# One chunk earlier for the transposes of the hidden rows, an earlier start for the weight loads, and `silu` ahead of a copy, in a hybrid RG-LRU, retention and expert-choice MoE step

## The chip, the cores and the metric

The kernel runs on one core of one Trainium2 chip. The metric is the device time of the whole program in microseconds. Of a core, five engines appear here: TensorE (PE in the profile; its weight loads are a row of their own, PEld), VectorE (DVE), ScalarE (ACT), GpSimd (POOL) and SyncE (SP), which issues most transfers. Each engine runs its own instructions in the order in which they are written, and waits on semaphores for the others.

## The reference

The reference is one inference step of a block with two request groups, 512 latent tokens and 128 context tokens, model width 1024. After a mixer (a bidirectional RG-LRU beside bidirectional retention), each group goes through an expert-choice SwiGLU layer with 16 experts; each expert picks its best 64 latent and 16 context tokens, 80 rows in all:

```python
probs = jax.nn.softmax((h @ router_w).astype(jnp.float32), axis=-1)
gate, idx = lax.top_k(jnp.swapaxes(probs, 1, 2), cap)
xs = h[b_idx, idx]
hid = jax.nn.silu(jnp.einsum('becd,edf->becf', xs, wg)) * jnp.einsum('becd,edf->becf', xs, wu)
ye = jnp.einsum('becf,efd->becd', hid, wd) * gate[..., None].astype(h.dtype)
return jnp.zeros_like(h).at[b_idx, idx].add(ye)
```

`wg` and `wu` are 1024 x 2048 per expert, `wd` is 2048 x 1024, all in float32. A residual, norms and adaLN modulation stand around it. The outputs are both groups' tokens and the new context states.

## The kernel before, in words

Everything up to the expert layer takes about the first 530 us; the change concerns what follows. The 16 experts are worked through one after another. An expert's weights, 24 MB, come in 24 chunks of 1 MB (128 partitions x 2048 numbers), through a ring of eight landing places (`raw` and part of `arena`). Precision comes from splitting: for each chunk ScalarE writes `w_hi`, a rounded copy (line 279), VectorE writes `w_lo = raw - w_hi` (line 285), and TensorE multiplies with both (lines 947, 948 and 951 for gate and up, 961, 962 and 965 for down): eight matmuls that need `w_hi`, then four that need `w_lo`. ScalarE and VectorE work three chunks ahead of TensorE: at step i they split chunk i + 3, into three buffers, and ScalarE may do so once TensorE has finished chunk i (semaphore `w_used`).

The order of a body, the loop's unit, is written out: 24 steps that begin in the middle of one expert and end in the middle of the next. In short names, where g is gate, u is up, d is down, the digit after it is the block, and p the part of it:

- steps 0 to 3: g1p0 to g1p3 of this expert
- steps 4 to 7: d0p0, d0p1, d1p0, d1p1
- steps 8 to 11: u1p0 to u1p3
- steps 12 to 15: g0p0 to g0p3 of the next expert
- steps 16 to 19: d2p0, d2p1, d3p0, d3p1 of this expert
- steps 20 to 23: u0p0 to u0p3 of the next expert

The last expert's body (`last`) has no next expert and only 16 steps: g1, u1, d0, d1, d2, d3. The first expert's g0 and u0 stand ahead of the loop (`FIRST_CHUNKS`). So there are 15 full bodies and the last one.

After a gate block ScalarE applies `silu` to its two halves (`silu`, line 619); after the up block VectorE multiplies (`hidden`, line 1390), which gives two quarters of `hid`. Each quarter is then turned: TensorE transposes it into bank 6 (`hid_T`, line 974, four small matmuls), ScalarE copies that to the rounded `act_hi` (`hidT_hi`, line 623), and VectorE writes the remainder `act_lo` (`hidT_lo`, line 1394). I call the four quarters' turns T0 to T3. A transpose waits for its own quarter of `hid` and, but for T0, for the `act_lo` of the quarter before, since they share bank 6. Quarters 0 and 1 are written at step 23 of the body before, 2 and 3 at step 11. Behind which chunk each turn is done, on all three engines alike, is the table in `turn_after`, lines 248 to 252.

At steps 5 and 9 the next expert's 80 rows are taken in as well, one half each: they are gathered by an indirect transfer of GpSimd (`gather_rows`, line 1476) into `xg`, transposed (line 937), scaled and shifted by VectorE (lines 1373 and 1377, `gathered`), rounded by ScalarE (line 612) and split by VectorE (line 1383).

SyncE issues the weight loads, each when its landing place is free (`load`, line 269). Ahead of the loop's first load it waits, at line 357, for the first gather to have landed (`xg_in`), among others. The table of the picked tokens, `slot_tok`, is written at line 1362, with the semaphore `tok_rd`; the first gather is issued on it.

Of the kernel before, what the change touches and what calls it, by code (L numbers as in the profile page):

```python
# [54 lines left out]
N_BODY = N_EXP + 8  # L55
# [16 lines left out]
def build(nc, x_ctx, x_lat, vectors, state_ret, ada_w, ada_b, norm_mix_post, norm_ffn_post, w_in, lru_wa, lru_wi,  # L72
# [27 lines left out]
    def region(at, *shape):  # L100
# [94 lines left out]
    h2_ps, h2_act, h2_dve, lg_ps, lg_sub, lg_exp, pr_rd, pt_ps, sl_rd, sl_ps, tok_rd, fz = map(sem, (  # L195
        "h2_ps", "h2_act", "h2_dve", "logits_ps", "logits_less_max", "logits_exp", "probs_ready", "probsT_ps",
        "slots_ready", "slots_ps", "slot_tokens_ready", "zeros_ready"))
    xn2_out, xg_in = sem("xn2_rows_out"), sem("gathered_rows_in")
# [18 lines left out]
    def prologue_source(n):  # L217
        if n < N_WIN:
            return block_cols(aw, ADA_FIRST[n // 2], n % 2)
        if n < N_MID:  # L220
            return block_cols(wi, WIN[(n - N_WIN) // 2], n % 2)
        if n < N_GATES:
            return block_cols(aw, ADA_MID[(n - N_MID) // 2], n % 2)
        if n < N_WOUT:
            return block_cols(aw, ADA_GATES[(n - N_GATES) // 2], n % 2)
        return block_cols(wo, (n - N_WOUT) // 2, n % 2)

    def expert_source(e, kind, b, part):

        if kind == "d":  # L230
            w = exp_down[bass.ds(e, 1), b * 512:(b + 1) * 512, :].rearrange("o (p j) n -> p (o j) n", p=P)
            return w[:, 2 * part:2 * part + 2, :]
        w = {"g": exp_gate, "u": exp_up}[kind]
        w = w[bass.ds(e, 1), :, b * D:(b + 1) * D].rearrange("o (k p) n -> p (o k) n", p=P)
        return w[:, 2 * part:2 * part + 2, :]

    def body_chunks(last):

        if last:
            order = [("g", 1, 0), ("u", 1, 0), ("d", 0, 0), ("d", 1, 0), ("d", 2, 0), ("d", 3, 0)]  # L240
        else:
            order = [("g", 1, 0), ("d", 0, 0), ("d", 1, 0), ("u", 1, 0), ("g", 0, 1), ("d", 2, 0), ("d", 3, 0), ("u", 0, 1)]
        return [(kind, b, part, nxt) for kind, b, nxt in order for part in range(2 if kind == "d" else 4)]
# [3 lines left out]

    def turn_after(last, kind, b, part):

        at = {("g", 1, 1): 0, ("g", 1, 3): 1}  # L250
        at.update({("d", 0, 1): 2, ("d", 1, 1): 3} if last else {("g", 0, 1): 2, ("g", 0, 3): 3})
        return at.get((kind, b, part))

    def chunk_view(buf, n, cols):
# [2 lines left out]
    def landed(n):  # L257

        return ring[n % RAW] if n < N_RING else ring[RING_SLOT[(n - N_RING) % RING]]


    def load(sp_e, n, e, src, cols):
        before = n - RAW if n < N_RING + RAW - 1 else n - RING
        slot = n % RAW if n < N_RING else RING_SLOT[(n - N_RING) % RING]
        if n >= RAW:
            if n < N_EXP + RAW:
                sp_e.wait_ge(lo_pool, before + 1)
            sp_e.wait_ge(lo_dve, e * PER_E + (before + 1))
        sp_e.dma_start(landed(n).rearrange("p (k n) -> p k n", n=cols), src).then_inc(raw_in[slot], 16)

    def split_hi(act, n, e=0):
        if n < N_RING:
            act.wait_ge(raw_in[n % RAW], 16 * (n // RAW + 1))
        else:
            slot, turn = RING_SLOT[(n - N_RING) % RING], (n - N_RING) // RING + 1
            act.wait_ge(raw_in[slot], e * (16 * PER_E // RING) + 16 * (turn + (N_RING // RAW if slot < RAW else 0)))
        if n >= WS:
            act.wait_ge(w_used, e * PER_E + (n - WS + 1))
        nc.scalar.copy(w_hi[:, n % WS, :], landed(n)).then_inc(hi_done, 1)  # L279
# [13 lines left out]
    def used(eng, n, e=0):  # L293

        eng.wait_ge(w_used, e * PER_E + (n + 1))
# [28 lines left out]
    @block.sync  # L324
    def _(sync):
        for n in range(N_EXP):
            load(sync, n, 0, prologue_source(n), 512)
            if n == N_WIN + 6:

                sync.wait_ge(gw_0, 2)  # L330
                for kind, w in ((0, lru_wa), (1, lru_wi)):
                    for par_h in range(2):
                        at = slice(64 * par_h, 64 * par_h + 64)
                        for d in range(2):
                            heads = w[d, par_h::2].rearrange("h i j -> i h j")
                            for i in range(2):
                                sync.dma_start(gw[i][at, :, kind, d, at], heads[:, 2 * i:2 * i + 2, :]).then_inc(gw_in, 16)
        for i, (kind, b, part) in enumerate(FIRST_CHUNKS[:-1]):
            load(sync, N_EXP + i, 0, expert_source(0, kind, b, part), D)
        sync.wait_ge(fz, 1)  # L340
        for t in range(TILES):
            sync.dma_start(f_rows[t * P:(t + 1) * P, :], zeros).then_inc(f_zero, 16)
        for t in range(TILES):
            sync.wait_ge(xn2_rd, t + 1)
            sync.dma_start(xn2_rows[t * P:(t + 1) * P, :], xn2[:, t, :]).then_inc(xn2_out, 16)

        sync.wait_ge(xn2_out, 16 * TILES)
        sync.wait_ge(h2_ps, 2 * TILES)
        kind, b, part = FIRST_CHUNKS[-1]
        load(sync, N_EXP + len(FIRST_CHUNKS) - 1, 0, expert_source(0, kind, b, part), D)  # L350

        def body(e, last):
            for i, (kind, b, part, nxt) in enumerate(body_chunks(last)):
                load(sync, N_BODY + i, e, expert_source(e + nxt, kind, b, part), D)


        sync.wait_ge(xg_in, 16)
        sync.wait_ge(f_zero, 16 * TILES)
        sync.wait_ge(x1_sq, TILES)
        sync.wait_ge(x1_rd, TILES)  # L360
        with sync.Fori(0, LAST) as e:
            sync.compute_val(e * (FF * D) * 4)
            body(e, False)
        body(LAST, True)

        sync.wait_ge(lo_dve, LAST * PER_E + N_BODY + 9)
        sync.dma_start(ffn_post, norm_ffn_post.partition_broadcast(P)).then_inc(post_in, 16)
        sync.wait_ge(gr_ev, 8)
        sync.wait_ge(f_add, 16 * NEXP)
        for t in range(TILES):  # L370
            sync.dma_start(facc[:, t, :], f_rows[t * P:(t + 1) * P, :]).then_inc(f_in[t], 16)

        sync.wait_ge(out_lru, 16)
        sync.wait_ge(out_ret, 16 * 2 * HEADS)
        sync.wait_ge(out_y, 16 * TILES)
# [3 lines left out]
    def _(act):  # L379
# [230 lines left out]
        def gathered_half(e, pr2, hf):  # L610
            act.wait_ge(xs_f, 2 * e + (hf + 1))
            nc.scalar.copy(xs[pr2][0][:, 4 * hf:4 * hf + 4, :], xs_tmp[:, hf, :].rearrange("p (k s) -> p k s", k=4)).then_inc(xs_h, 1)  # L612
# [4 lines left out]
        def silu(n, e, b):  # L617
            used(act, n, e)
            nc.scalar.activation(sgl[0:SLOTS, b % 2, :], psum[b % 2][0:SLOTS, :], ACT.Silu).then_inc(sl_ev, 1)

        def hidT_hi(e, b):
            act.wait_ge(ht_ps, 4 * e + (b + 1))
            nc.scalar.copy(hidT[b % 2][0], psum[6][:, 0:4 * SLOTS]).then_inc(ht_hi, 1)
# [8 lines left out]
        def body(e, pr2, last):  # L632
            chunks = body_chunks(last)
            for i, (kind, b, part, nxt) in enumerate(chunks):
                if not last and i in (5, 9):
                    gathered_half(e + 1, 1 - pr2, i // 9)
                if not last or i + WS < len(chunks):
                    split_hi(act, N_BODY + i + WS, e)
                turn = turn_after(last, kind, b, part)
                if turn is not None:  # L640
                    hidT_hi(e, turn)
                if kind == "g" and part == 3:
                    silu(N_BODY + i, e, 2 * b)
                    silu(N_BODY + i, e, 2 * b + 1)
                if kind == "d" and b == 3 and part == 1:
                    used(act, N_BODY + i, e)
                    act.wait_ge(gate_rd, e + 1)
                    if not isinstance(e, int) or e:
                        act.wait_ge(f_add, 16 * e)
                    for hf in range(2):  # L650
                        nc.scalar.activation(ye[0:SLOTS, hf * 512:(hf + 1) * 512], psum[4 + hf][0:SLOTS, :], ACT.Copy,  # L651
                                             scale=gate[0:SLOTS, :]).then_inc(ye_rd, 1)

        body(0, 0, False)
        body(1, 1, False)
        with act.Fori(2, LAST - 1, 2) as e:
            body(e, 0, False)
# [911 lines left out]
```

## Time and profile before

| | us |
|---|---|
| median of three runs | 1702.56 |
| the three runs | 1706.05, 1702.56, 1702.18 |
| the profiled execution, its own time | 1706.05 |
| its span, first to last instruction | 1704.2 |
| TensorE busy | 1551.0 |
| VectorE busy | 1271.9 |
| ScalarE busy | 999.6 |

The profiled execution is the first of the three runs. Times in the rows count from the start of its span. A row of a timeline names the start, the duration, the engine, the line, the operation with the tiles it writes and reads, how many were merged, and in brackets the idle time ahead of it with what ended it. The ends of matmuls are modelled, so the next one can start before the end shown.

### The profile page before, as it was taken

To read this page: it belongs to the slowest core of one execution; us is meant where nothing else is said; L and a number is where in the kernel's file an instruction comes from. 1 tells how busy PE (TensorE), PEld (TensorE's weight loads), DVE (VectorE), ACT (ScalarE), POOL (GpSimd) and SP (SyncE) were. 2 spreads that over 40 slices of the span, in tenths; PEclk is the share of its full clock that TensorE was granted. 3 is DMA by queue.
4 is the path that set the end of the run, shared out by engine and by line. 5 is a ranking of instruction groups with operands and counts; after the bars stand their busy time and mean duration, and the time that the engine had idled before them with its cause. 6 is when DMAs were issued, how large, how long until landed. Compare 5 with 4: busy or idle time off the path is not lost.

```text
span 1704.2 us, 19435 instructions
## 1 busy us (share of the span) xinstructions
PE 1551.0 (91%) x7025; PEld 1057.6 (62%) x7025; DVE 1271.9 (75%) x1133; ACT 999.6 (59%) x813; POOL 197.8 (12%) x100
## 2 busy tenths in 40 slices
PE   5699989778984999999999999999999999999991
PEld 2588766554872666666666666666666666666661
DVE  4615555675266888888988889888888888888883
ACT  6223435224241777776776767777677776777761
POOL 5421321126000000000000000000000000000000
PEclk9799999888956999999999999999999999999995
DMA  9311111348126999999999999999999999999953
GB/s 349 115 50 51 59 52 62 101 139 311 61 79 239 347 362 365 377 355 383 353 367 385 358 374 356 359 388 355 367 372 352 387 357 364 369 353 388 358 240 131
DMA packets 123637, 476.73 MB, mean 280 GB/s; under 512 B 11470, under 2 KB 13770, under 8 KB 107212
## 3 DMA queue, kind: packets, MB, share of 16 engines
q1 hardware_dynamic: 113792, 453.54, 71.6%
q0 software_dynamic: 3072, 10.49, 2.5%
q10 hardware_dynamic: 6732, 12.15, 2.0%
q8 instruction: 26, 0.43, 0.1%
q14 instruction: 15, 0.12, 0.0%
HBM read 462.51 MB, written 13.64 MB: 279 GB/s over the span
## 4 chain that ended last, share of the span: by engine, by line
PE 52%; DVE 21%; issue 12%; ACT 10%; DMA 2%; POOL 1%; ACTq 0%; SPq 0%; DVEq 0%; POOLq 0%
DVE w_lo L285 11%; PE bank L951 7%; PE bank L947 7%; PE bank L948 7%; ACT w_hi L279 7%; PE bank L961 4%; PE bank L965 4%; PE bank L962 4%; PE bank L317 4%; PE bank L316 4%; PE bank L318 4%; DMA raw<-in_ada_w 1%; PE bank L974 1%; DVE arena L1377 1%; DVE arena L1390 1%
## 5 line engine op out<-in xcount | busy, mean ns | idle before, releaser
L285 DVE TENSOR_TENSOR w_lo<-raw,w_hi 128x2048 fp32r<-128x2048 f32 (+1 forms) x235 | 518.3, 2211 | 225.7 <-ACT w_hi L279 225.7
L279 ACT CAST w_hi<-raw 128x2048 fp32r<-128x2048 f32 x235 | 445.7, 1910 | 214.3 <-PE bank L951 67.3
L285 DVE TENSOR_TENSOR w_lo<-arena,w_hi 128x2048 fp32r<-128x2048 f32 x189 | 426.9, 2285 | 52.7 <-ACT w_hi L279 52.7
L947 PE MATMUL bank<-w_hi,act_lo 128*80 128x512 f32 x1024 | 406.4, 397 | 2.6 <-DVE act_lo L1383 2.3
L279 ACT CAST w_hi<-arena 128x2048 fp32r<-128x2048 f32 x189 | 358.0, 1910 | 80.8 <-PE bank L951 79.8
L948 PE MATMUL bank<-w_hi,act_hi 128*80 128x512 f32 x1024 | 402.6, 393 | 0.0
L951 PE MATMUL bank<-w_lo,act_hi 128*80 128x512 f32 x1024 | 280.4, 395 | 3.7 <-DVE w_lo L285 3.7
L947 PEld LDWEIGHTS bank<-w_hi,act_lo 128*80 128x80 f32 x1024 | 153.5, 150 | 89.8 <-ACT w_hi L279 6.9
L951 PEld LDWEIGHTS bank<-w_lo,act_hi 128*80 128x80 f32 x1024 | 150.6, 148 | 94.1 <-DVE w_lo L285 10.8
L961 PE MATMUL bank<-w_hi,act_lo 128*80 128x512 f32 x512 | 204.1, 399 | 0.0
L962 PE MATMUL bank<-w_hi,act_hi 128*80 128x512 f32 x512 | 201.5, 393 | 0.0
L948 PEld LDWEIGHTS bank<-w_hi,act_hi 128*80 128x80 f32 x1024 | 152.0, 148 | 79.5 <-issue 0.5
L1487 POOL DMA_INDIRECT f_rows<-arena,slot_tok x16 | 26.8, 1673 | 1075.0 <-ACT arena L651 1075.0
L965 PE MATMUL bank<-w_lo,act_hi 128*80 128x512 f32 x512 | 139.6, 394 | 0.0
L285 POOL TENSOR_TENSOR w_lo<-raw,w_hi 128x512 fp32r<-128x512 f32 x40 | 102.0, 2559 | 280.5 <-ACT w_hi L279 280.5
L965 PEld LDWEIGHTS bank<-w_lo,act_hi 128*80 128x80 f32 x512 | 76.0, 148 | 43.0 <-issue 0.7
L961 PEld LDWEIGHTS bank<-w_hi,act_lo 128*80 128x80 f32 x512 | 77.6, 152 | 39.4 <-issue 1.1
L612 ACT CAST act_hi<-arena 128x320 fp32r<-128x320 f32 x32 | 14.7, 461 | 146.4 <-DVE arena L1377 146.4
L962 PEld LDWEIGHTS bank<-w_hi,act_hi 128*80 128x80 f32 x512 | 76.1, 149 | 38.4 <-issue 0.4
L316 PE MATMUL bank<-act_lo,w_hi 128*128 128x512 f32 (+1 forms) x256 | 88.8, 347 | 2.4 <-DVE arena L1105 2.4
L317 PE MATMUL bank<-act_hi,w_lo 128*128 128x512 f32 (+1 forms) x256 | 87.8, 343 | 0.0
L318 PE MATMUL bank<-act_hi,w_hi 128*128 128x512 f32 (+1 forms) x256 | 87.3, 341 | 0.0
(206 smaller groups left out, 1533.2 us busy)
## 6 DMA issues: line engine op xcount, KB each, us to landing
raw<-in_exp_up SPq DMA_DIRECT2D x66, 1024.0 KB, 6.7
raw<-in_exp_gate SPq DMA_DIRECT2D x65, 1024.0 KB, 9.0
raw<-in_exp_down SPq DMA_DIRECT2D x64, 1024.0 KB, 8.2
arena<-in_exp_down SPq DMA_DIRECT2D x64, 1024.0 KB, 7.1
arena<-in_exp_gate SPq DMA_DIRECT2D x63, 1024.0 KB, 8.9
arena<-in_exp_up SPq DMA_DIRECT2D x62, 1024.0 KB, 9.9
raw<-in_ada_w SPq DMA_DIRECT2D x24, 1024.0 KB, 5.7
raw<-in_w_in SPq DMA_DIRECT2D x12, 1024.0 KB, 5.0
```

Source lines behind the costliest of these rows:

```text
L279: nc.scalar.copy(w_hi[:, n % WS, :], landed(n)).then_inc(hi_done, 1)
L285: ops.tensor_tensor(w_lo[:, n % WS, at], landed(n)[:, at], w_hi[:, n % WS, at], ALU.subtract).then_inc(done, 1)
L316: nc.tensor.matmul(out, lh, rl, start=start, stop=False, **kw)
L317: nc.tensor.matmul(out, ll, rh, start=False, stop=False, **kw)
L318: return nc.tensor.matmul(out, lh, rh, start=False, stop=stop, **kw)
L947: mm(dst, x[1][:, kk, :], wh[:, j, at], start=(kk == 0), stop=False)
L948: mm(dst, x[0][:, kk, :], wh[:, j, at], start=False, stop=False)
L951: last = mm(dst, x[0][:, kk, :], wl[:, j, at], start=False, stop=(kk == 7))
L961: mm(psum[4 + q][0:SLOTS, :], x[1], wh[:, j, at], start=(b == 0 and half == 0 and j == 0), stop=False)
L962: mm(psum[4 + q][0:SLOTS, :], x[0], wh[:, j, at], start=False, stop=False)
L965: last = mm(psum[4 + q][0:SLOTS, :], x[0], wl[:, j, q * 512:(q + 1) * 512], start=False, stop=(b == 3 and half == 1 and j == 1))
L1487: nc.gpsimd.indirect_dma_start(f_rows[:, :], bass.IndirectOffsetOnAxis(ap=slot_tok[0:SLOTS, e:e + 1], axis=0), ye[0:SLOTS, :], None, compu ...
```

## The change

Three edits. The table of turns moves T0 and T1 from behind g1p1 and g1p3 to behind g1p0 and g1p2, and, in the full bodies, T2 and T3 from behind g0p1 and g0p3 to behind g0p0 and g0p2. SyncE waits for `tok_rd` in place of the first gather's `xg_in`. On ScalarE, in a step that has both, `silu` comes ahead of the copy of a turn.

```diff
 
     def turn_after(last, kind, b, part):
 
-        at = {("g", 1, 1): 0, ("g", 1, 3): 1}
-        at.update({("d", 0, 1): 2, ("d", 1, 1): 3} if last else {("g", 0, 1): 2, ("g", 0, 3): 3})
+        at = {("g", 1, 0): 0, ("g", 1, 2): 1}
+        at.update({("d", 0, 1): 2, ("d", 1, 1): 3} if last else {("g", 0, 0): 2, ("g", 0, 2): 3})
         return at.get((kind, b, part))
...
-        sync.wait_ge(xg_in, 16)
+        sync.wait_ge(tok_rd, 1)
         sync.wait_ge(f_zero, 16 * TILES)
...
                 if not last or i + WS < len(chunks):
                     split_hi(act, N_BODY + i + WS, e)
+                if kind == "g" and part == 3:
+                    silu(N_BODY + i, e, 2 * b)
+                    silu(N_BODY + i, e, 2 * b + 1)
                 turn = turn_after(last, kind, b, part)
                 if turn is not None:
                     hidT_hi(e, turn)
-                if kind == "g" and part == 3:
-                    silu(N_BODY + i, e, 2 * b)
-                    silu(N_BODY + i, e, 2 * b + 1)
```

On TensorE, in the middle of a full body, this is where T2 stands (line 974 is the transposes; the ten rows with a minus are the chunk g0p1):

```order
-L945 REGISTER_ALU
-L947 MATMUL bank<-w_hi,act_lo 80x512
-L948 MATMUL bank<-w_hi,act_hi 80x512
-L947 MATMUL bank<-w_hi,act_lo 80x512
-L948 MATMUL bank<-w_hi,act_hi 80x512
-L947 MATMUL bank<-w_hi,act_lo 80x512
-L948 MATMUL bank<-w_hi,act_hi 80x512
-L947 MATMUL bank<-w_hi,act_lo 80x512
-L948 MATMUL bank<-w_hi,act_hi 80x512
-L951 MATMUL bank<-w_lo,act_hi 80x512 x4
 L971 REGISTER_ALU
 L974 MATMUL bank<-const,arena 128x80 x4
```

The chunk g0p1 no longer stands ahead of T2 but behind it; T3 moves ahead of g0p3 in the same way.

On VectorE, from the second product of step 11 to the `act_lo` of T2, before:

```order
L1390 TENSOR_TENSOR arena<-bank,arena 80x512
L282 REGISTER_ALU
L285 TENSOR_TENSOR w_lo<-raw,w_hi 128x2048
L1421 ISA
L1421 COPY gate<-slots 80x1
L282 REGISTER_ALU
L285 TENSOR_TENSOR w_lo<-arena,w_hi 128x2048
L282 REGISTER_ALU
L285 TENSOR_TENSOR w_lo<-arena,w_hi 128x2048
L1394 TENSOR_TENSOR act_lo<-bank,act_hi 128x320
```

and in the changed kernel, at the same place:

```order
L1390 TENSOR_TENSOR arena<-bank,arena 80x512
L282 REGISTER_ALU
L285 TENSOR_TENSOR w_lo<-raw,w_hi 128x2048
L1421 ISA
L1421 COPY gate<-slots 80x1
L282 REGISTER_ALU
L285 TENSOR_TENSOR w_lo<-arena,w_hi 128x2048
L1394 TENSOR_TENSOR act_lo<-bank,act_hi 128x320
```

One weight split fewer stands ahead of T2's `act_lo`; the products of line 1390 keep their place.

On ScalarE, over steps 9 to 15 (line 279 is the weight copy, 623 the copy of a turn, 619 `silu`), before:

```order
L279 CAST w_hi<-raw 128x2048 x3
L279 CAST w_hi<-arena 128x2048 x2
L623 CAST act_hi<-bank 128x320
L279 CAST w_hi<-arena 128x2048 x2
L623 CAST act_hi<-bank 128x320
L619 ACTIVATE arena<-bank 80x512 x2
```

and in the changed kernel:

```order
L279 CAST w_hi<-raw 128x2048 x3
L279 CAST w_hi<-arena 128x2048
L623 CAST act_hi<-bank 128x320
L279 CAST w_hi<-arena 128x2048 x2
L623 CAST act_hi<-bank 128x320
L279 CAST w_hi<-arena 128x2048
L619 ACTIVATE arena<-bank 80x512 x2
```

Both copies of a turn stand one weight copy earlier, and the last of them no longer directly ahead of `silu`. The order of SyncE's and of GpSimd's instructions is unchanged; on SyncE another semaphore is waited for.

## Rows read from the trace of the kernel before

**Rows 1.** The page: busy time, share of the span and instructions of each engine.

```profile
PE 1551.0 (91%) x7025; PEld 1057.6 (62%) x7025; DVE 1271.9 (75%) x1133; ACT 999.6 (59%) x813; POOL 197.8 (12%) x100
```

**Rows 2.** Windows over the full bodies: busy us by engine, clock, DMA share, GB/s.

```profile
578.00:1633.00 1055.00, 1042.38 (x4679) 672.39 (x4678) 916.20 (x646) 755.88 (x541) 55.12 (x29) 1.00 0.99 367
```

**Rows 3.** Waits of TensorE, 575 to 1620 us: total, times, longest.

```profile
PE bank L974 <- DVE act_lo L1394: 8.6, 15, 0.6
PE bank L951 <- DVE w_lo L285: 3.7, 15, 0.3
```

**Rows 4.** Timeline of ScalarE: step 5 in the first and the fifteenth body.

```profile
583.33 0.46 ACT L612 CAST act_hi<-arena 128x320 fp32r<-128x320 f32 x1 [3.42 <-DVE arena L1377]
...
1568.23 0.46 ACT L612 CAST act_hi<-arena 128x320 fp32r<-128x320 f32 x1 [3.42 <-DVE arena L1377]
```

**Rows 5.** Timeline of TensorE, then one row of ScalarE: steps 12 to 16 of a body.

```profile
1020.07 0.46 PE L947 MATMUL bank<-w_hi,act_lo 128*80 128x512 f32 x1
...
1022.40 1.15 PE L951 MATMUL bank<-w_lo,act_hi 128*80 128x512 f32 x4 [0.25 <-DVE w_lo L285]
1023.39 0.39 PE L947 MATMUL bank<-w_hi,act_lo 128*80 128x512 f32 x1
...
1026.17 0.59 PE L974 MATMUL bank<-const,arena 80*128 80x80 f32 x4
1026.56 0.43 PE L947 MATMUL bank<-w_hi,act_lo 128*80 128x512 f32 x1
...
1031.21 1.09 PE L951 MATMUL bank<-w_lo,act_hi 128*80 128x512 f32 x4
1032.86 0.70 PE L974 MATMUL bank<-const,arena 80*128 80x80 f32 x4 [0.56 <-DVE act_lo L1394]
1033.37 0.43 PE L961 MATMUL bank<-w_hi,act_lo 128*80 128x512 f32 x1
...
1023.59 1.91 ACT L279 CAST w_hi<-arena 128x2048 fp32r<-128x2048 f32 x1
```

**Rows 6.** Timeline of VectorE: the same stretch.

```profile
1024.46 1.28 DVE L1390 TENSOR_TENSOR arena<-bank,arena 80x512 f32<-80x512 f32 x2
...
1027.92 4.48 DVE L285 TENSOR_TENSOR w_lo<-arena,w_hi 128x2048 fp32r<-128x2048 f32 x2
1032.33 0.48 DVE L1394 TENSOR_TENSOR act_lo<-bank,act_hi 128x320 fp32r<-128x320 f32 x1
```

**Rows 7.** Line 1390: durations in ns, min/median/max, first and last start.

```profile
L1390 DVE TENSOR_TENSOR arena<-bank,arena x64: 672/678/682, 565.0 to 1643.6; 80x512 f32<-80x512 f32 x64
```

**Rows 8.** Timelines of VectorE and TensorE: step 0 of the next body.

```profile
1057.15 1.28 DVE L1390 TENSOR_TENSOR arena<-bank,arena 80x512 f32<-80x512 f32 x2
...
1057.41 1.08 PE L951 MATMUL bank<-w_lo,act_hi 128*80 128x512 f32 x4
```

**Rows 9.** Timelines of ScalarE and TensorE: steps 3 and 4 of that body.

```profile
1069.39 1.07 ACT L619 ACTIVATE arena<-bank 80x512 f32<-80x512 f32 x2
1070.46 1.91 ACT L279 CAST w_hi<-arena 128x2048 fp32r<-128x2048 f32 x1
...
1069.34 1.09 PE L965 MATMUL bank<-w_lo,act_hi 128*80 128x512 f32 x4
```

**Rows 10.** Gathers, first loads: timelines, second gather's landing, and all sixteen's (min/median/max).

```profile
529.42 1.08 POOL L1476 DMA_INDIRECT arena<-xn_rows,slot_tok  x1 [85.03 <-DVE slot_tok L1362]
...
533.46 0.77 PE L937 MATMUL bank<-const,arena 80*128 80x80 f32 x4 [4.63 <-DMA arena<-xn_rows,slot_tok]
...
533.69 1.68 SPq L269 DMA_DIRECT2D arena<-in_exp_gate  x3
...
536.61 0.92 POOL L1476 DMA_INDIRECT arena<-xn_rows,slot_tok  x1 [6.10 <-PE bank L937]
...
arena<-xn_rows,slot_tok POOLq DMA_INDIRECT x1, 8.3
...
DMA to landing us min/median/max: 3.9/10.1/10.8
```

**Rows 11.** Clock: a window and a row of TensorE early on; four matmuls at 542.

```profile
32.00:36.00 4.00, 1.21 (x6) 1.00 1.04 380
...
35.88 0.41 PE L692 MATMUL bank<-w_lo,cond 128*66 128x512 f32 x1 [2.79 <-POOL w_lo L285]
...
542.09 1.75 PE L951 MATMUL bank<-w_lo,act_hi 128*80 128x512 f32 x4
```

## The prediction

> **What bounds the kernel now.** I read the page's busy line first: the tensor engine is busy for 91% of the span, VectorE for 75%, ScalarE for 59% [rows 1]. Then one row of windows over the fifteen looping expert bodies: the granted clock is 1.00 throughout and 367 GB/s flow with the DMA engines 0.99 busy [rows 2], yet the list of waits of the tensor engine over those bodies names no transfer. It names VectorE's `act_lo` of line 1394 fifteen times, once a body, 0.6 us at the longest [rows 3]. So in a body TensorE runs chunk after chunk, and the little it loses it loses to VectorE. One body takes (1568.23 - 583.33) / 14 = 70.35 us, from the first and the last of fifteen rows at the same place [rows 4].
>
> Then the timelines of one body, TensorE's and VectorE's beside each other, around the steps that the change moves [rows 5, 6]. The names are those of the description above: T2 and T3 are the transposes of the third and fourth quarter of `hid`, which stand today after chunks g0p1 and g0p3 of the next expert's gate. Reading: g0p0 ends at 1023.39 (the next matmul starts there, 0.16 us before the modelled end 1022.40 + 1.15), T2 runs 1026.17 to 1026.56, the last four matmuls of g0p3 start at 1031.21, so T3 could start at 1031.21 + 1.09 - 0.16 = 1032.14. It starts at 1032.86: a wait of 0.72 us for VectorE's `act_lo`, which ends at 1032.33 + 0.48 = 1032.81. From that pair the hand-over from VectorE to TensorE is 0.05 us. VectorE itself runs late here: it starts the two products `hid` (line 1390) that T2 and T3 read only at 1024.46, more than 4 us after their chunk was finished (the next one starts at 1020.07), because two gathered halves and the weight splits stand ahead of them in its order.
>
> **The change, part by part.** *T2 one chunk earlier.* T2 would now start at 1023.39. But the row it transposes is written by the first of the two products: 1024.46 + 0.68 = 1025.14 [rows 6, 7], with the hand-over 1025.19. TensorE stands for 1.80 us. Nothing pulls the product forward: it stands where it stood in VectorE's order, and VectorE's next free moment before it does not move. What is queued behind the waiting transposes is chunk g0p1 and all that follows; ScalarE's copy of T2's result waits too, but its next split only needs g0p1. Transposes that follow a wait take 0.51 us up to the next matmul instead of 0.39 (1032.86 to 1033.37 against 1026.17 to 1026.56), so T2 ends at 1025.70. *T3 one chunk earlier.* The two chunks between T2's end and T3's ready time took 1032.14 - 1026.56 = 5.58 us, 2.79 each, so T3 stands at 1025.70 + 5.58 = 1031.28. It needs T2's `act_lo`; in the new order of VectorE only one split of the pair that starts at 1027.92 stands ahead of it, so it starts at 1027.92 + 2.20 = 1030.12 (2.20 is the pair's 4.48 less the 2.29 of its last), ends at 1030.60, 0.63 us ahead of need. So T3's wait of 0.72 goes. T3 takes 0.39 and g0p3 2.79: the down chunk starts at 1034.46 instead of 1033.37. That is 1.80 - 0.72 = 1.08 us per body (0.01 is rounding). With 15 bodies [rows 3]: **+16.2 us**. It is not given back before the next body, as the waits of ScalarE and VectorE after this place end on TensorE's chunks, which all move along.
>
> *T0 and T1 one chunk earlier*, for which I set nothing. T1 keeps its distance of two chunks from T0. Their products are written when VectorE has no gathered half ahead of it: the first one ends at 1057.15 + 0.68 = 1057.83, the chunk g1p0 at 1057.41 + 1.08 - 0.16 = 1058.33 [rows 8]. 0.50 us of cover; if it were gone and as large a wait as T2's stood there, it would cost 16 times 1.8 less 0.5. In the last body T2 and T3 keep their places.
>
> *ScalarE's `silu` ahead of the copy of a transpose.* No step carries both any more, so the two lines never swap against each other; what is left is that the copy for T1 is gone from between split and `silu`. The next split starts at 1070.46, the moment when the pair of `silu` ends (1069.39 + 1.07), so the chain of waits runs there. But it also needs its chunk, which ends at 1069.34 + 1.09 - 0.16 = 1070.27, and such a copy starts 0.20 us behind its chunk (1023.39 to 1023.59) [rows 5, 9]. That gives 1070.47: nothing won. Without that lag it would be at most 0.19 us in each of 16 bodies, 3 us.
>
> *SyncE's wait.* Today the first three loads of the loop go out at 533.69, when the gather of expert 0's rows has landed: it was issued at 529.42 and landed 3.9 us later, and the tensor engine waits 4.63 us for it until 533.46 [rows 10]. With the wait on the slot table, ready before 529.42, the three loads go out at about 529.5, beside the gather. The loads win nothing: their first reader comes behind the first eight chunks, over 20 us later, and in the bodies TensorE waits for nothing but VectorE [rows 3]. The gather loses. The only rows for a gather beside loads: the second one, issued at 536.61, 2.9 us behind the three loads, took 8.3 us, and over all sixteen the median is 10.1 and the longest 10.8. Low bound 0 (its own issue is not moved, so no gain is possible), high bound 10.8 - 3.9 = 6.9. I take the middle of 8.3 and 10.1 less 3.9, **+5.3 us**, as the gather meets three loads with nothing of them done. All of it is on the path: TensorE, VectorE and ScalarE all stand at that moment.
>
> The Trainium skill (DMA: Bandwidth & Descriptors, Queues, rings and completion order) says that each DMA engine alternates between its queues by packets of some 9 to 17 descriptors, up to 64. By that rule the gather would stand behind one packet of a load and not behind two loads; taking that packet as one load's share, 1024 KB at 367 GB/s, an estimate from the page and rows 2, the term would be 2.9 us and the sum 19.1. The 8.3 us of rows 10 speak for more.
>
> Sum: 16.2 + 5.3 = 21.5 us. It is a difference to one execution, of 1706.05 us (its span 1704.2 and 1.85 around it). That execution is the slowest of three (1702.18 to 1706.05), so I add it to their median: 1702.56 + 21.5 = **1724.1 us**.
>
> **The rivals.** (1) *The gather isn't held up.* It gets its share between the loads and lands as alone: 1702.56 + 16.2 = 1718.8. For it: it is small (80 rows), and one queue against another. Against: every gather beside loads took at least twice its lone time. (2) *T2's wait is absorbed.* VectorE and ScalarE catch up while TensorE stands, and what TensorE loses it finds again: 1702.56 + 5.3 = 1707.9 or a little less. For it: VectorE is the late engine here. Against: outside T3 TensorE has one wait in a body, of 0.3 us at most, and it comes ahead of T2 [rows 3, 5]. (3) *Faster.* The products are there when T2 asks, so that only T3's wait goes: 15 times 0.72 is 10.8 us, less 5.3 for the gather, 1697.1. It decides at 1023.39: the first product must be written by then, 1.75 us earlier than in rows 6. For it: T0's product is in time. Against: VectorE goes from split to product without a gap, and nothing ahead of the product is moved. (4) *The clock falls* to 1.2 GHz after the longer stand: at that level four matmuls took 1.75 us instead of 1.09 [rows 5, 11], so 0.66 times 3 for a chunk, 15 times 2.0 is 30 us more, 1754. Against: after an idle of 2.79 us at 33 us the granted clock stayed at 1.00, with TensorE busy for only 1.21 of 4 us [rows 11].
>
> **How the numbers follow.** Forecast 70%, (1) 16%, (2) 7%, (3) 3%, (4) 4%. The range: from rival (1) less 4 us for cover that is smaller than read (T2's wait a quarter shorter, or the 3 us of `silu`), 1714, up to both terms at their high bound, 16.2 + 6.9, with some 4 us for a run as slow as the slowest of before, 1730. It holds the forecast and rival (1). A difference of 0.3%, 5 us, is about what can be told from none. Faster 0.03 is rival (3), same 0.04 is over half of rival (2), the rest slower.
>
> **What would show it.** In the profile of after: a wait of TensorE at line 974 for VectorE's line 1390 of about 1.8 us, 15 times, and none for line 1394; bodies of 71.4 us; the first gather landing 8 to 10 us after issue, with line 937 waiting as long and the first three loop loads at 529.5; DMA in no other wait; clock 1.00. I am wrong if the wait at line 974 is under 1 us or the body under 70.9, or if the gather lands in 4 to 5 us.

## The result: 1731.5 us, slower by 1.6%

The changed kernel takes 1731.51 us (median of four executions, 1728.08 to 1733.39; the profiled one, 1724.27, is not among them), against 1703.57 for the kernel before in four (1702.18 to 1706.05). The ratio is 1.0161, 95% interval 1.0139 to 1.0181: 27.4 us on 1702.56, from 23.7 to 30.8. The sign and two of the terms were as forecast, the size was not: 21.5 us stood there, and the measured time lies above the range, which ended at 1730.

The profiled executions differ by less, 1722.5 us of span against 1704.2. That pair misleads. In the profile of before the first gather goes out at 529.42 [rows 10], in that of after at 523.42, though nothing of the change lies ahead of it. In the fourteen profiles of this study the moment lies between 520.9 and 529.4 whatever the kernel. So the 6.0 us are luck of one execution, and the account below counts from the gather on: there it is 1722.5 - 523.42 = 1199.1 us against 1704.2 - 529.42 = 1174.8, 24.3 us more.

The waits of TensorE over the full bodies of after (columns: total, times, longest):

```profile
PE bank L974 <- DVE arena L1390: 24.8, 15, 1.7
PE bank L951 <- DVE w_lo L285: 3.7, 15, 0.3
PE bank L947 <- ACT w_hi L279: 0.2, 1, 0.2
```

Against [rows 3], the first row has changed its releaser: the transposes wait for the product of line 1390 and no longer for `act_lo`, 24.8 us in place of 8.6. The timeline of TensorE in one body, from the end of g0p0 to the down chunk, answers to [rows 5]:

```profile
1030.74 1.15 PE L951 MATMUL bank<-w_lo,act_hi 128*80 128x512 f32 x4 [0.25 <-DVE w_lo L285]
1033.54 0.71 PE L974 MATMUL bank<-const,arena 80*128 80x80 f32 x4 [1.65 <-DVE arena L1390]
1034.04 0.44 PE L947 MATMUL bank<-w_hi,act_lo 128*80 128x512 f32 x1
...
1039.65 0.59 PE L974 MATMUL bank<-const,arena 80*128 80x80 f32 x4
...
1042.85 0.40 PE L961 MATMUL bank<-w_hi,act_lo 128*80 128x512 f32 x1
```

and VectorE's over the same stretch to [rows 6]:

```profile
1032.81 1.27 DVE L1390 TENSOR_TENSOR arena<-bank,arena 80x512 f32<-80x512 f32 x2
...
1038.47 0.48 DVE L1394 TENSOR_TENSOR act_lo<-bank,act_hi 128x320 fp32r<-128x320 f32 x1
```

T2 could start at 1030.74 + 1.15 - 0.16 = 1031.73 and starts at 1033.54: 1.81 us, where 1.80 was worked out. The list above has fifteen such waits, 24.8 us of idle in sum, 1.65 each. T3, at 1039.65, waits for nothing. From the four matmuls of g0p0 to the down chunk it is 12.11 us, before 10.97 (1033.37 - 1022.40): 1.14 us more.

The first gather, the first loads of the loop and the transposes that wait for the rows, in the timelines of GpSimd, SyncE and TensorE, answer to [rows 10]:

```profile
523.42 1.08 POOL L1476 DMA_INDIRECT arena<-xn_rows,slot_tok  x1 [85.03 <-DVE slot_tok L1362]
...
523.51 1.68 SPq L269 DMA_DIRECT2D arena<-in_exp_gate  x3
...
532.68 0.77 PE L937 MATMUL bank<-const,arena 80*128 80x80 f32 x4 [9.85 <-DMA arena<-xn_rows,slot_tok]
```

and this is its landing time in us, from the transfers by line:

```profile
arena<-xn_rows,slot_tok POOLq DMA_INDIRECT x1, 9.1
```

9.1 us instead of 3.9, and TensorE waits 9.85 us instead of 4.63: +5.2 us, where 5.3 was set.

What was not in the sum is in the timeline of ScalarE, step 5 of consecutive bodies of after, and at the ends the first body and the fifteenth, as in [rows 4]:

```profile
581.72 0.46 ACT L612 CAST act_hi<-arena 128x320 fp32r<-128x320 f32 x1 [3.42 <-DVE arena L1377]
...
869.43 0.46 ACT L612 CAST act_hi<-arena 128x320 fp32r<-128x320 f32 x1 [3.42 <-DVE arena L1377]
...
940.94 0.46 ACT L612 CAST act_hi<-arena 128x320 fp32r<-128x320 f32 x1 [3.42 <-DVE arena L1377]
...
1013.79 0.46 ACT L612 CAST act_hi<-arena 128x320 fp32r<-128x320 f32 x1 [3.42 <-DVE arena L1377]
...
1587.27 0.46 ACT L612 CAST act_hi<-arena 128x320 fp32r<-128x320 f32 x1 [3.42 <-DVE arena L1377]
```

Most bodies take 71.51 us (940.94 - 869.43). The next one takes 72.85. Three of the fifteen are 72.8 to 73.2 us long, and in each TensorE's clock has fallen behind T2's wait. Two windows of TensorE in the long body (busy us, granted clock, DMA share, GB/s):

```profile
956.00:961.00 5.00, 3.10 (x14) 0.96 0.82 296
961.00:966.00 5.00, 5.00 (x19) 0.70 0.98 354
```

and its timeline there:

```profile
960.69 0.81 PE L974 MATMUL bank<-const,arena 80*128 80x80 f32 x4 [1.65 <-DVE arena L1390]
961.23 0.69 PE L947 MATMUL bank<-w_hi,act_lo 128*80 128x512 f32 x1
961.72 0.63 PE L948 MATMUL bank<-w_hi,act_hi 128*80 128x512 f32 x1
962.15 0.63 PE L947 MATMUL bank<-w_hi,act_lo 128*80 128x512 f32 x1
...
963.85 0.48 PE L947 MATMUL bank<-w_hi,act_lo 128*80 128x512 f32 x1
...
964.41 1.09 PE L951 MATMUL bank<-w_lo,act_hi 128*80 128x512 f32 x4
```

After the wait of 1.65 us six matmuls stand 0.42 to 0.49 us apart, the level of 1.2 GHz, and soon 0.24 again: from T2's first next matmul to the four with `w_lo` 964.41 - 961.23 = 3.18 us, where a body without a fall has 1.90 (1034.04 to the same four at 1035.94). That is the 1.3 us. In the first body the low stretch is a little longer and costs 1.6 us (73.15 - 71.51), so the three falls cost 4.3 us together.

The clock falls at one more place, and there in the kernel before too. In the last body stand eight small matmuls on 5 partitions (line 856), and TensorE waits for nothing around them. Three windows of TensorE in the kernel before (columns as above; no weight load is left) and its timeline:

```profile
1661.00:1663.00 2.00, 2.00 (x6) 1.00 0.00 0
1663.00:1665.00 2.00, 2.00 (x6) 0.52 0.00 0
1665.00:1667.00 2.00, 2.00 (x7) 0.62 0.00 0
...
1658.90 3.69 PE L856 MATMUL bank<-rows,const 5*128 5x512 f32 x8
...
1663.45 0.63 PE L962 MATMUL bank<-w_hi,act_hi 128*80 128x512 f32 x1
1663.88 0.63 PE L961 MATMUL bank<-w_hi,act_lo 128*80 128x512 f32 x1
```

From the last body's T3 to the last chunk of weights it takes 1668.79 - 1652.85 = 15.9 us here, and 14.4 (1687.50 - 1673.13) in the changed kernel, where the clock stayed up. In the fourteen profiles this stretch took 14.4, 15.9 or 17.5 to 17.9 us, and no edit goes with one of them: kernels with the turns of before have 15.9 and 17.5, kernels with all four turns moved have all three. So the profiled pair adds up: 17.4 for fifteen bodies of 1.16 us more, 5.2 for the gather and 4.3 for the falls is 26.9; less 1.6 for the fall that the changed kernel was spared at its end, and less 0.8 for a clock that had risen earlier in its first chunk (from the wait for the rows to step 5 of the first body 49.04 us against 49.87), is 24.5, measured 24.3.

### The profile page after: what moved, and what is told of

The parts are those of the page before. It is cut to its first block, busy times and chain, and to the rows that moved or that the text cites. A ratio compares the mean times of both kernels' runs of the same rounds, so it can differ in the third digit from the quotient of the medians.

```text
span 1722.5 us, 19435 instructions
## 1 busy us (share of the span) xinstructions
PE 1546.8 (90%) x7025; PEld 1053.4 (61%) x7025; DVE 1275.4 (74%) x1133; ACT 998.3 (58%) x813; POOL 197.7 (11%) x100
## 4 chain that ended last, share of the span: by engine, by line
PE 59%; DVE 16%; issue 10%; ACT 10%; DMA 2%; POOL 1%; ACTq 0%; SPq 0%; DVEq 0%; POOLq 0%
PE bank L947 10%; PE bank L948 10%; PE bank L951 10%; DVE w_lo L285 7%; ACT w_hi L279 7%; PE bank L965 4%; PE bank L961 4%; PE bank L962 4%; PE bank L317 4%; PE bank L316 4%; PE bank L318 4%; PE bank L974 2%; DMA raw<-in_ada_w 1%; DVE arena L1377 1%; PE bank L898 1%
```

## The experiments

Theory A: what my sum lacked is the falls of the clock. Theory B: it belongs to SyncE's edit. Theory C: it belongs to T0 and T1. Ratios are to the kernel before, with 95% intervals.

**SyncE's edit alone** (`xg_in` to `tok_rd` in the kernel before).

> The kernel before with SyncE's edit alone (its wait on the slot table in place of the first gather). Three theories of why the change cost about 28 us and not 21.5. Theory A: the terms are the early T2 (its wait less T3's, about 1.1 us in each of 15 bodies), the held-up first gather (5.2 us), and, missing in my sum, falls of the TensorE clock behind T2's wait in some of the bodies, 1.5 us each. It expects +5.2 us here (ratio 1.003), the first gather landing about 9 us after issue, clock 1.00 in every body. Theory B: the clock is beside the point and the missing 6 us belong to the early loads, which cost more in most executions than in the profiled one: +11 us here (1.0065). Theory C: T0 and T1 one chunk earlier cost the missing part: +5.2 here, as A.

Measured: 1.0046 (1.0028 to 1.0063), +7.8 us (4.8 to 10.7). Its waits of TensorE at the start:

```profile
PE bank L937 <- DMA arena<-xn_rows,slot_tok: 9.8, 1, 9.8
```

The bodies take 70.35 us as before, with the clock at 1.00 in all of them. The profile shows 5.2 us and the interval holds 5.2; it leaves out theory B's 11 by very little, so this run alone does not decide.

**The turns alone** (the changed kernel with `xg_in`).

> The changed kernel with SyncE's wait as before: the table of turns and the order of silu alone. Theory A: +22 to 23 us (1.013), bodies of 71.5 us, and of 73 us where the clock falls behind T2's wait. Theory B: +16 to 17 us (1.010). Theory C: +22 to 23 us, without falls of the clock.

Measured: 1.0133 (1.0111 to 1.0156), +22.6 us. Bodies of 71.5 us and three of 72.8 to 73.1, each with a clock under 1.00 behind T2. Theory B's 1.010 is outside; A's and C's time is in, and the falls, which C did not expect, are there.

**T2 and T3 alone** in the kernel before:

```diff
-        at.update({("d", 0, 1): 2, ("d", 1, 1): 3} if last else {("g", 0, 1): 2, ("g", 0, 3): 3})
+        at.update({("d", 0, 1): 2, ("d", 1, 1): 3} if last else {("g", 0, 0): 2, ("g", 0, 2): 3})
```

> The kernel before with only T2 and T3 moved one chunk earlier. Theory A: the same as with all four turns moved, +22 us (1.013), since T0 and T1 find their products written. Theory B: +16 to 17 us. Theory C: 5 to 6 us less than with all four turns moved.

Measured: 1.0111 (1.0090 to 1.0132), +18.9 us. Bodies of 71.45 us, four of them 1.3 to 1.6 us longer. So two turns carry most of it. The time does not tell the theories apart: the intervals of this run and of the one before overlap, and the 16 to 17 us of B and C are inside this one. The profiles put T0 and T1 at 0.06 us a body.

**T0 and T1 alone.**

> The kernel before with only T0 and T1 moved one chunk earlier. If their products are in time, as rows 8 say: no wait of TensorE at T0 or T1, bodies of 70.35 us or at most 0.1 longer (the difference of 0.06 us between the bodies with four turns moved and with two), ratio 1.000 to 1.001. If theory C is right after all: +5 us.

Measured: 1.0019 (1.0006 to 1.0032), +3.2 us (1.0 to 5.4), more than the 0.9 us that fifteen bodies of 70.41 explain. The waits of TensorE are those of before, 15 at line 974 for `act_lo` and none for line 1390. Theory C's 5 us are inside the interval, near its upper end. The profiled execution, counted from the gather on, is 2.3 us longer than that of before: 0.9 in the fifteen bodies and nearly all the rest in the last one, where the clock stayed low for longer (17.5 us from T3 to the last chunk, against 15.9). The run with one extra load further down, whose turns are those of before, has 17.5 there too, so this need not come from T0 and T1. Whether they cost more than the 0.9 us in the executions without a profile is open.

**TensorE kept at work in T2's wait.** In the changed kernel:

```diff
+            if b == 2:
+                for _ in range(6):
+                    tr(psum[6][:, 0:P], ident, ident)
             pe.wait_ge(hid_rd, 4 * e + (b + 1))
```

> The changed kernel, with six transposes of the constant identity into bank 6 ahead of T2's wait, so that TensorE works for about 1.4 us of the 1.7 us in which it otherwise stands; the result is not used. Theory A: T2 comes no later, no body shows a clock under 1.00, and the kernel is about 5 us faster than the change (ratio to before about 1.013 instead of 1.016). Theories B and C: no difference to the change (1.016), or slower by what the extra transposes take.

Measured: 1.0131 (1.0108 to 1.0154). In its timeline line 973 are the six transposes and 977 is T2:

```profile
602.61 0.82 PE L973 MATMUL bank<-const 128*128 128x128 f32 x6
604.42 0.71 PE L977 MATMUL bank<-const,arena 80*128 80x80 f32 x4 [0.99 <-DVE arena L1393]
```

The windows over the bodies (columns as in [rows 2]):

```profile
588.00:1640.00 1052.00, 1033.00 (x4675) 669.31 (x4674) 903.67 (x633) 740.32 (x529) 55.14 (x29) 1.00 0.98 360
```

and the wait that is left:

```profile
PE bank L977 <- DVE arena L1393: 14.9, 15, 1.0
```

The fill took 0.8 us and not the 1.4 that I had expected, but it split the stand. T2 comes no earlier, every body takes 71.5 us, and none shows a fall: 0 of 15, against 10 of 45 in the three profiles with T2's bare wait (3, 3 and 4). The ratio is lower than the changed kernel's by 0.0030, 5 us, as theory A has it; the two come from different sets of runs and their intervals overlap, so the time alone would not prove it. Without falls the sum is 17.4 + 5.2 = 22.6 us, and 1.0131 is 22.3. That the falls are gone once TensorE works in the wait is what the profiles show.

**Is the product late because of the gathered halves?** In the kernel before, the next expert's rows are taken in at steps 2 and 7 on VectorE and ScalarE, and behind steps 1 and 6 on TensorE. VectorE's part of the edit:

```diff
-                if not last and i in (5, 9):
-                    gathered(e + 1, i // 9)
-                    gathered_lo(e + 1, 1 - pr2, i // 9)
+                if not last and i in (2, 7):
+                    gathered(e + 1, i // 7)
+                    gathered_lo(e + 1, 1 - pr2, i // 7)
```

> The kernel before with the next expert's rows taken in at steps 2 and 7 instead of 5 and 9, turns as before. If VectorE's lateness in steps 9 to 15 comes from the second half standing just ahead of the products, T3's wait and the wait for w_lo in step 12 go (up to 1.8 us a body), but the half at step 2 stands between the remainder of T0 and that of T1 and the down chunk of step 6 may wait for T1's remainder, about 1 us: bodies of 69.6 us, -11 us (0.993).

Measured: 0.9944 (0.9923 to 0.9966), -9.5 us, bodies of 69.85. The waits at lines 974 and 951 are gone and this one has come, the down chunk of step 6 for T1's remainder, as expected:

```profile
PE bank L961 <- DVE act_lo L1394: 11.7, 15, 0.9
```

**The same with T0 and T1 one chunk earlier**, the half of the change that was free.

> The same with T0 and T1 moved one chunk earlier, as in the change, and T2 and T3 left where they were, SyncE as before. T1's remainder is then in time for step 6 too. Bodies of about 69.0 us instead of 70.35, so 15 times 1.35, -20 us (0.988), clock 1.00 in all bodies. If the late VectorE is not what costs the time, no gain.

Measured: 0.9898 (0.9879 to 0.9916), -17.4 us, bodies of 69.0. TensorE's waits in the bodies sum to 0.7 us, one wait for a gather.

**All four turns of the change, with the rows at steps 1 and 6** and SyncE as before.

> All four turns one chunk earlier, as in the change, SyncE as before, and the next expert's rows taken in at steps 1 and 6. If T2's wait comes only from the two gathered halves ahead of the product on VectorE, it shrinks from 1.8 us to 0.3 or less, the clock no longer falls in any body, and the bodies take 69.0 to 69.3 us instead of 71.5: ratio about 0.989. If the product is late for another reason, T2's wait stays over 1 us and the ratio over 1.

Measured: 1.0204 (1.0182 to 1.0227), a miss. The product is in time, as the theory said, and a transfer is late in its stead. The wait of TensorE:

```profile
PE bank L937 <- DMA arena<-xn_rows,slot_tok: 33.7, 14, 3.0
```

and the timelines of TensorE and GpSimd at one of the fourteen places:

```profile
703.13 0.50 PE L937 MATMUL bank<-const,arena 80*128 80x80 f32 x4 [2.44 <-DMA arena<-xn_rows,slot_tok]
...
690.34 1.70 POOL L1487 DMA_INDIRECT f_rows<-arena,slot_tok  x1 [69.32 <-ACT arena L651]
692.34 2.13 POOL L1476 DMA_INDIRECT arena<-xn_rows,slot_tok  x1 [0.31 <-issue]
```

The gather at 692.34 is queued behind the scatter of the expert before (line 1487), which waits 69.32 us for ScalarE's result, and lands some 10.8 us later, when TensorE is already past step 0. Here too the clock falls in five bodies, behind waits of up to 3 us for the transfer. The profiled execution is the mildest of five: it took 1720.59 us at a mean granted clock of 0.947, the other four 1736.27 to 1742.95 at 0.936 to 0.941, while the kernel before, in the same set of runs, stayed at 0.946 to 0.952. So a profile can show fewer falls than most executions have.

**The same with the gather issued one body earlier** on GpSimd:

```diff
         gather_rows(0)
+        gather_rows(1)
         for e in range(NEXP):
-            if e < LAST:
-                gather_rows(e + 1)
+            if e + 2 < NEXP:
+                gather_rows(e + 2)
             scatter_rows(e)
```

> All four turns one chunk earlier, gathered rows taken in at steps 1 and 6, and on GpSimd each gather issued ahead of the scatter of two experts before, not behind that of one before. Theory: with the rows at steps 1 and 6 T2's wait was gone, but TensorE waited up to 3 us a body for the gather, which is queued behind the scatter. Issued one body earlier the gather is in time: no wait of TensorE over 0.4 us in a body, no fall of the clock, bodies of 69.0 to 69.3 us, about -19 us (0.989). Rival: the early T2 costs something of its own, and the bodies stay over 70.3 us (ratio 1.00 or more).

Measured: 0.9893 (0.9868 to 0.9919), bodies of 69.2 us, no fall of the clock in them. So the early T2 is harmless once its product is written in time; what made it dear was VectorE's order ahead of it.

**And with only T0 and T1 early.**

> The same with only T0 and T1 one chunk earlier. Bodies of 68.9 us, -20 to -22 us (0.988): at most 2 to 4 us better than with the rows at steps 2 and 7 (0.9898), since T2 and T3 have more time. Rival: the same as that one, as VectorE then sets no wait in either.

Measured: 0.9867 (0.9846 to 0.9888), -22.6 us, median 1682.47. The windows over its bodies:

```profile
588.00:1600.00 1012.00, 1011.78 (x4577) 659.98 (x4576) 895.41 (x628) 740.21 (x529) 59.45 (x28) 1.00 0.99 376
```

and the only wait of TensorE left in them:

```profile
PE bank L951 <- DVE w_lo L285: 0.2, 1, 0.2
```

TensorE is busy for 1011.78 of 1012 us, and a body takes 68.9. It has the lowest time of the study, but its interval overlaps those of the run before it (0.9893) and of the one with the rows at steps 2 and 7 (0.9898); by the bodies, 68.94 us against 69.19 and 69.00, it is ahead of both by little. So T2 and T3 one chunk earlier cost 0.25 us a body here and gain nothing.

**How is the gather held up?** Extra loads of 1 MB beside the first gather, in the kernel before; each is a load that the loop issues again. The edit for one, without the line that makes the semaphore:

```diff
+        sync.wait_ge(tok_rd, 1)
+        for m in range(1):
+            sync.dma_start(landed(N_BODY + m).rearrange("p (k n) -> p k n", n=D), expert_source(0, "g", 1, m)).then_inc(dup_in, 16)
         sync.wait_ge(xg_in, 16)
+        sync.wait_ge(dup_in, 16)
```

> The kernel before, with one extra load of 1 MB (the loop's first, issued twice) beside the first gather. How is the gather held up? If it stands behind all load bytes issued about when it is: 1 MB is 2.9 us at 360 GB/s, so it lands about 6 to 7 us after issue (3.9 alone, 9.1 beside three). If queues take turns and it waits for one packet of a load however many are queued: about as long as beside three, 8 to 9 us.

> The same with two extra loads. Behind all bytes: 8 to 9.5 us; if it falls between the second and the third load: as beside three, 9.1 us; if queues take turns by a packet: as with one load.

Landing of the first gather with one load beside it, from the transfers by line:

```profile
arena<-xn_rows,slot_tok POOLq DMA_INDIRECT x1, 6.5
```

and with two:

```profile
arena<-xn_rows,slot_tok POOLq DMA_INDIRECT x1, 9.8
```

Alone 3.9, with one load 6.5, with two 9.8, with three 9.1 (9.1 to 9.2 in the three profiles that have them; one and two are one execution each). The first two loads add 2.6 and 3.3 us, about what 1 MB takes at 367 GB/s, the third nothing. That does not mean that the gather lands behind two loads. From the transfers by line, in the changed kernel, the first of the three loads by itself and then all three (the last number is the median of the times to landing):

```profile
arena<-in_exp_gate SPq DMA_DIRECT2D x1, 1024.0 KB, 6.8
...
arena<-in_exp_gate SPq DMA_DIRECT2D x3, 1024.0 KB, 10.1
```

So the first load, issued at 523.51, lands at 530.3, the second, issued about 0.6 us later, at about 534.2, and the gather in between, at 532.5. With two extra loads it lands ahead of the second as well. The packets show why it takes so long all the same. Queue 1 carries the loads, queue 0 the gather; from the gather's issue, 523.4 to 528.6 and then 528.6 to 532.1 us (packets, MB, share of 16 engines):

```profile
q1 hardware_dynamic: 238, 0.97, 75.7%
...
q1 hardware_dynamic: 189, 0.71, 70.4%
q0 software_dynamic: 96, 0.33, 30.2%
```

The gather's first packet comes 5.2 us after its issue, when the loads have moved 0.97 MB, about one of them; then its 96 packets take 3.4 us with load packets among them. Alone they start after 1.8 us and take 1.7; beside one load, 4.1 and 1.9; beside two, 5.7 and 3.5. So it is held up twice: by about the bytes of one load ahead of it, and by sharing with the next. The second load brings the sharing; the third adds nothing.

The rule of the Trainium skill that I weighed (DMA: Bandwidth & Descriptors, Queues, rings and completion order: the engines take turns between queues by packets), read as one load's share ahead of the gather, gave an estimate of 2.9 us. The traces are near it for the first packet, which came 2.3, 3.9 and 3.4 us later beside one, two and three loads than alone. The sharing behind it, which the estimate left out, is the rest of the 5.2 us.

## Why the prediction was right or wrong, point by point

- **T2's wait**: right. 1.81 us measured for 1.80 in the body read, and a wait for line 1390 in 15 of 15 bodies.
- **T3's wait goes**: right, and nothing of T2's wait was given back before the next body; rival (2) is out. Without a fall the body took 71.51 - 70.35 = 1.16 us more, not 1.08: about 0.06 of it is T0 and T1, by the bodies with two and with four turns moved (71.45 and 71.51), which I had set at nothing. In sum 17.4 us and not 16.2.
- **T0 and T1**: their 0.9 us in fifteen bodies stood at nothing. The measured time leaves room for more (3.2 us, 1.0 to 5.4).
- **ScalarE's order**: nothing was set for it, and the reason stands: in the changed kernel no step carries both, so the third edit by itself swaps no two instructions. What moves on ScalarE, moves by the table of turns. The 0.06 us for T0 and T1 is the same with the `silu` edit (71.51 - 71.45) and without it (70.41 - 70.35).
- **The gather**: right in size, 5.2 us for 5.3; rival (1) is out. That the size came so close is partly luck: it was the middle of two rows, from gathers that met the loads at another moment, and how the loads hold the gather up was not worked out.
- **The clock**: this is the step that failed. The sum had nothing for it. I held rival (4) against the forecast, all fifteen bodies or none, at 4%, on the strength of one row: 2.79 us of idle at 33 us with the clock at 1.00 [rows 11]. One row can't show that a thing doesn't happen, and the same trace had the counterexample, the fall at 1663 us with TensorE at work throughout. Behind the wait of 1.65 us the clock fell in 10 of 45 bodies. The price was too high as well: 2.0 us for a chunk at the lower level, while six to eight matmuls ran there, 1.3 to 1.6 us. The right term was part of both: some bodies times 1.3 us or a little more. With the three of the profile it is 4.3 us, and 17.4 + 5.2 + 4.3 = 26.9 us, inside the measured 23.7 to 30.8. How many bodies fall in an execution without a profile isn't seen; the measured 27.4 us need three to four, its interval allows one to six. The mean granted clock of the four measured executions is 0.945, of the profiled one 0.948, so they spent more time at the lower level; but the kernel before ranges from 0.945 to 0.952 itself, so it isn't shown that this time lies behind T2.
- **The range** followed from this: its upper end had 4 us for a slow execution and nothing for a clock that falls now and then.
- Of the signs that I named, body time of 71.4, the wait at line 974, the gather and the first loads came as written, and "clock 1.00" did not.

## What to carry to other kernels

A consumer moved ahead does nothing for its producer: look up when the input is written, in the producer's own order, before you count the wait that goes. When TensorE was always busy and gets a new wait, even a short one, price a fall of its clock in some of the repetitions, not in all or none, and look for what fills the wait. Before you put a fall at nothing, look through the whole trace for windows with a granted clock under 1.00. The wait for VectorE was worth removing at its cause, the two gathered halves ahead of the product; the transfer that was then late had been queued behind a scatter that it does not depend on.

## What the runs showed of the hardware that I had not expected

- TensorE's granted clock fell to the 1.2 GHz level behind a wait of 1.65 us in 10 of 45 bodies, and stayed there for six to eight matmuls of 512 columns. With 0.8 us of transposes in the same wait, leaving 0.99 us idle, it fell in none of 15.
- It also fell with TensorE at work throughout: in the last body of the kernel before, behind eight small matmuls on 5 partitions (line 856), to 0.52 in a window of 2 us. In 3 of 14 profiles it did not fall there.
- A gather of 80 rows beside loads of 1 MB took 3.9, 6.5, 9.8 and 9.1 us with 0, 1, 2 and 3 of them. With three, its first packet moved after 0.97 MB of the loads, and it landed ahead of the second load.
- The first 520 to 530 us, the same work in every kernel here, vary by 8.5 us between profiled executions, more than the gather's term. One pair of profiles can't be subtracted across them.
